# Another order for the expert items of a mixture-of-experts layer, worked out on the chip

**Profile.** One profiled execution on the slowest core, in us unless ns is written; L12 is line 12 of the kernel. 1 busy time (PEld: TensorE's weight loads), 2 busy tenths in 40 slices (PEclk: granted clock), 3 DMA queues, 4 the chain that ended last, 5 costly groups with the idle time before them and its releaser, 6 DMA issues.

```text
span 1582.3 us, 29140 instructions
## 1 busy us (share of the span) xinstructions
PE 1451.6 (92%) x10620; PEld 804.0 (51%) x10621; DVE 481.4 (30%) x1227; ACT 425.0 (27%) x668; POOL 301.6 (19%) x202
## 2 busy tenths in 40 slices
PE   5999998999997899999989999999999999889997
PEld 5999886688796333333433443343334433223442
DVE  5296366400124313212222222223222222212221
ACT  5433446322222122121122222122222212121222
POOL 5453254455511010010000001000100000100001
PEclk9999999899997899999999999999999999989999
DMA  7223112223428899999999999999999999999996
GB/s 209 83 80 107 54 54 67 73 93 101 166 74 346 319 352 393 407 401 413 400 393 392 388 371 387 399 397 401 402 400 396 385 387 400 402 398 397 398 393 224
DMA packets 122152, 470.68 MB, mean 297 GB/s; under 512 B 12614, under 2 KB 47954, under 8 KB 89288
## 3 DMA queue, kind: packets, MB, share of 16 engines
q1 hardware_dynamic: 113688, 452.97, 73.1%
q0 software_dynamic: 7392, 17.27, 4.6%
q10 hardware_dynamic: 1040, 0.00, 0.0%
HBM read 459.11 MB, written 17.96 MB: 302 GB/s over the span
## 4 chain that ended last, share of the span: by engine, by line
PE 62%; DMA 22%; DVE 9%; issue 4%; ACT 2%; POOL 1%; POOLq 1%; ACTq 0%; SPq 0%; DVEq 0%
PE bank L1623 21%; DMA ring<-in_w_gate_up 13%; PE bank L1651 10%; PE bank L1336 7%; PE bank L1337 6%; PE bank L1338 6%; DMA y_acc<-work,idx 5%; PE bank L1658 4%; DMA work<-hf_rows,idx_next 3%; PE bank L1636 2%; PE bank L1595 1%; DVE work L1266 1%; PE bank L1567 1%; PE bank L1419 1%; PE bank L1633 1%
## 5 line engine op out<-in xcount | busy, mean ns | idle before, releaser
L1623 PE MATMUL bank<-ring,work 128*32 128x512 f32 (+2 forms) x3968 | 592.7, 602 | 35.9 <-DMA ring<-in_w_gate_up 20.7
L1623 PEld LDWEIGHTS bank<-ring,work 128*32 128x32 f32 (+2 forms) x3968 | 171.8, 119 | 395.4 <-issue 345.8
L1651 PE MATMUL bank<-ring,work 128*32 128x256 f32 (+1 forms) x2160 | 166.9, 456 | 12.2 <-DVE work L1286 8.0
L891 ACT COPY work<-bank 128x512 f32<-128x512 f32 x64 | 37.5, 586 | 483.4 <-PE bank L1623 483.4
L1251 DVE COPY sc<-sc 128x2 f32<-128x2 f32 x32 | 5.4, 169 | 435.7 <-POOLq L657 435.7
L1658 PE MATMUL bank<-ring,work 128*64 128x512 f32 (+1 forms) x544 | 137.5, 612 | 0.0
L1651 PEld LDWEIGHTS bank<-ring,work 128*32 128x32 f32 x2160 | 89.6, 111 | 85.5 <-issue 30.4
L1336 PE MATMUL bank<-buf_s,h_high 128*128 128x256 f32 x384 | 113.1, 295 | 5.2 <-ACT ring L714 2.5
L1337 PE MATMUL bank<-buf_s,h_high 128*128 128x256 f32 x384 | 110.6, 288 | 0.0
L1338 PE MATMUL bank<-buf_s,h_low 128*128 128x256 f32 x384 | 110.4, 287 | 0.0
L648 POOL DMA_INDIRECT y_acc<-work,idx x16 | 23.4, 1460 | 414.4 <-issue 414.4
(11 more groups left out here) (301 smaller groups left out, 1946.4 us busy)
## 6 DMA issues: line engine op xcount, KB each, us to landing
ring<-in_w_gate_up SPq DMA_DIRECT2D x256, 1024.0 KB, 19.2
ring<-in_w_down SPq DMA_DIRECT2D x128, 1024.0 KB, 19.6
ring<-in_w_in SPq DMA_DIRECT2D x23, 1024.0 KB, 5.1
work<-in_x SPq DMA_DIRECT2D x8, 512.0 KB, 6.5
ring<-in_w_out SPq DMA_DIRECT2D x4, 1024.0 KB, 4.9
ring<-in_w_branch_b SPq DMA_DIRECT2D x4, 768.0 KB, 4.3
ring<-in_w_branch_a SPq DMA_DIRECT2D x4, 768.0 KB, 4.3
hf_rows<-work SPq DMA_DIRECT2D x4, 512.0 KB, 9.3
```

Of the source, the lines that this page charges most:

```text
L891: ae.copy(gu_tok[:, r, :], bank[:, r, :]).then_inc(gu_out_a, 1)
L1623: ins = pe.matmul(bank[rows, b, :], xgT[:, k, slots], ring[:, k, cols * BW:(cols + 1) * BW], start=(k == 0), stop=(k == KD - 1))
L1651: ins = pe.matmul(y_bank[c * QW:(c + 1) * QW, to:to + n], act[:, j, tile * QW:(tile + 1) * QW], ring[:, s, at + col:at + col + n], start=( ...
```

**Starting point.**

| what | value |
|---|---|
| median of 3 runs | 1587.38 us (1585.0 to 1588.3) |
| the profiled execution: its own time, its span | 1584.0 us, 1582.3 us |
| TensorE busy, share of the span | 1451.6 us, 92% |
| VectorE, ScalarE, GpSimd busy | 481.4, 425.0, 301.6 us |
| mean granted TensorE clock | 0.969 |
| weights of the experts, issues of 1 MB each | 256 (gate_up) and 128 (down), 19.2 and 19.6 us from issue to landing |
| gathers of rows, median to landing | 7.7 us (33 issues) |
| adds into `y_acc`, median to landing | 8.8 us (31 issues) |
| first product of the expert loop starts at | 514.07 us |
| the last item's output is scaled at | 1572.31 us |
| groups of adds for narrow items (GpSimd L643), for the others (L648) | 15, 16 |

**Reference program.**

```python
def moe_block(x, ...):
    hf = rms_norm(x, norm2_g).reshape(T, D)                  # T = 512, D = 1024
    logits = hf @ w_router + b_router                        # 32 experts
    top_v, top_e = lax.top_k(logits, 4)
    gates = softmax(top_v)
    # for each expert e, over the tokens that chose it (64 on average):
    gu = rows @ w_gate_up[e] + b_gate_up[e]                  # 1024 x 2048 weights
    gate, up = min(gu[:, :1024], 7), clip(gu[:, 1024:], -7, 7)
    act = (up + 1) * gate * sigmoid(1.702 * gate)
    y = act @ w_down[e] + b_down[e]                          # 1024 x 1024 weights
    # x + the sum over its 4 experts of gate * y
```

**Patch.** The list gets a full sort. Each item has a key, 64 times its number of tokens minus its place in the old list (so all keys differ); item 0 gets a very large key and unused places very small ones. TensorE spreads the keys over all partitions (a product of ones with the keys on a diagonal), VectorE counts the larger keys (the rank) and turns the rank into the new place, and a matrix `order` takes the place of `swap`. With 32 items the places are:

| place | item |
|---|---|
| 0 | expert 0, as before |
| 1, 3, ..., 25 | ranks 28, 27, ..., 16, narrowest first (rank 1 is the largest): narrow |
| 2, 4, ..., 26 | ranks 14, 13, ..., 2, growing: wide |
| 27, 28 | ranks 15 and 1: one wide item, then the one of up to 128 tokens |
| 29, 30, 31 | the three smallest |

The work on `swap` by GpSimd goes away, and with it four operations of VectorE. In their place stand seven small operations of VectorE ahead of `place_rows(0, ...)`, two at the key, one wait for TensorE, and nine after it. TensorE no longer waits for the list ahead of the first transposes of `xg_tok`, but behind them.

```diff
+    FIRST = 2.0 ** 17
+    SMALL_LAST = 3
...
-            pool.wait_ge(ends_ready, 1)
...
-            pool.tensor_scalar(swap, slots_iota[:, 0:64], swaps[:, 1:2], None, ALU.is_equal).then_inc(swap_ready, 1)
...
-            step(ve.scalar_tensor_tensor(out=cmpn, in0=cnt, scalar=-2.0 * E, in1=minus_e, op0=ALU.mult, op1=ALU.add))
-            step(ve.max(out=meta_sum, in_=cmpn))
-            step(ve.scalar_tensor_tensor(out=cmpe, in0=cmpn, scalar=meta_sum[:, 0:1], in1=ends, op0=ALU.is_equal,
-                                         op1=ALU.mult))
-            ve.tensor_reduce(tiny[:, 8:9], cmpe, AX_X, ALU.add).then_inc(ends_ready, 1)
+            count = ends[:, E - 1:E]
+            middle, half, jump, key_add, key = (tiny[:, c:c + 1] for c in (7, 8, 9, 10, 11))
+            step(ve.tensor_scalar(key_add, pcol[:, 0:1], count, -2.0 * FIRST, ALU.is_ge, ALU.mult))
+            step(ve.tensor_tensor(key_add, key_add, pcol[:, 3:4], ALU.add))
+            step(ve.tensor_scalar(middle, count, -float(SMALL_LAST), None, ALU.add))
+            step(ve.tensor_scalar(half, middle, 0.5, -0.25, ALU.mult, ALU.add))
+            step(ve.tensor_scalar(half, half, ROUND, None, ALU.add))
+            step(ve.tensor_scalar(half, half, -ROUND, None, ALU.add))
+            step(ve.tensor_scalar(jump, half, 2.0, -1.0, ALU.mult, ALU.add))
...
+            step(ve.scalar_tensor_tensor(out=key, in0=tiny[:, 3:4], scalar=float(MI), in1=key_add,
+                                         op0=ALU.mult, op1=ALU.add))
+            ve.tensor_scalar(keys, ident[:, 0:MI], key, None, ALU.mult).then_inc(key_ready, 1)
...
-            ve.tensor_copy(meta[:, 3:4], ends[:, E - 1:E]).then_inc(meta_ready, 1)
+            step(ve.tensor_copy(meta[:, 3:4], count))
+
+            rank, twice, at, small = (tiny[:, c:c + 1] for c in (12, 14, 15, 8))
+            ve.wait_ge(key_spread, 1)
+            step(ve.tensor_scalar(order, bank[:, 5, 0:MI], -0.5, key, ALU.add, ALU.is_gt))
+            step(ve.tensor_reduce(rank, order, AX_X, ALU.add))
+            step(ve.scalar_tensor_tensor(out=twice, in0=rank, scalar=2.0, in1=middle, op0=ALU.mult, op1=ALU.subtract))
+            ve.scalar_tensor_tensor(out=small, in0=rank, scalar=middle, in1=rank, op0=ALU.is_ge, op1=ALU.mult)
+            ve.tensor_scalar(at, twice, pcol[:, 5:6], pcol[:, 4:5], ALU.mult, ALU.add)
+            step(ve.tensor_scalar(twice, twice, 0.0, jump, ALU.is_gt, ALU.mult))
+            step(ve.tensor_tensor(at, at, twice, ALU.add))
+            step(ve.tensor_tensor(at, at, small, ALU.max))
+            ve.tensor_scalar(order, slots_iota[:, 0:MI], at, None, ALU.is_equal).then_inc(meta_ready, 1)
             ve.wait_ge(metarow_done, 1)
...
-            pe.wait_ge(swap_ready, 1)
+            pe.wait_ge(key_ready, 1)
+            pe.matmul(bank[:, 5, 0:MI], ones[:, :], keys, start=True, stop=True).then_inc(key_spread, 1)
             pe.wait_ge(meta_ready, 1)
             for c in range(4):
-                ins = pe.matmul(bank[0:1, 6, c * MI:(c + 1) * MI], meta[:, c:c + 1], swap, start=True, stop=True)
+                ins = pe.matmul(bank[0:1, 5, c * MI:(c + 1) * MI], meta[:, c:c + 1], order, start=True, stop=True)
             ins.then_inc(metarow_done, 1)
-            pe.wait_ge(meta_loaded, 1)
...
             transpose_x(2, 0)
             transpose_x(2, 1)
+            pe.wait_ge(meta_loaded, 1)
```

More of the change, by code:

```diff
@@ L172, in hybrid_layer @@
         dist = pt[:, 0:P].bitcast(I32)
+        MI = 64
         slots_iota, slots_twice = pt[:, 0:T], pt[:, T:T + P]
-        minus_e = pt[:, T + P:T + P + E]
-        swap = pt[:, T + P + E:T + P + E + 64]
-        swaps = pt[:, T + P + 96:T + P + 104]
+        order = pt[:, T + P:T + P + MI]
+        keys = pt[:, T + P + MI:T + 2 * P]
         halves = pt[:, T + 2 * P:T + 3 * P]
@@ L206, in hybrid_layer @@
         iota_e = sb("iota_e", [P, E])
-        pcol = sb("pcol", [P, 3])
+        pcol = sb("pcol", [P, 6])
         tiny = sb("tiny", [P, 16])
-        MI = 64
         meta_i = sb("meta_i", [1, 4 * MI], I32)[:, :]
@@ L241, in hybrid_layer @@
         pair_sum = scf[:, 1408:1408 + 2 * TT * E].rearrange("p (t k e) -> p t k e", t=TT, k=2)
-        meta_sum = scf[:, 1664:1664 + 8]
         bank = ctx.enter_context(nc.psum_tensor("bank", [P, 8, 512], F32))
@@ L305, in hybrid_layer @@
         gu_out_a, gu_out_b, gu_t = sem("gate_up_out_a"), sem("gate_up_out_b"), sem("gate_up_transposed")
-        ends_ready, swap_ready = sem("ends_ready"), sem("swap_ready")
+        key_ready, key_spread = sem("key_ready"), sem("key_spread")
         gates_ready, gatesT_t, gatesT_e, bsum_done, bsum_read, bias_added = (
@@ L594, in _ @@
                       allow_small_or_imprecise_dtypes=True)
-            pool.iota(minus_e, pattern=[[-1, E]], base=0, channel_multiplier=0,
-                      allow_small_or_imprecise_dtypes=True)
+            step(pool.iota(pcol[:, 3:4], pattern=[[1, 1]], base=0, channel_multiplier=-1,
+                           allow_small_or_imprecise_dtypes=True))
+            step(pool.memset(pcol[:, 4:5], 1.0))
+            pool.memset(pcol[0:1, 3:4], FIRST)
+            step(pool.memset(pcol[:, 5:6], -1.0))
+            pool.memset(pcol[0:1, 4:5], 0.0)
+            pool.memset(pcol[0:1, 5:6], 0.0)
             pool.iota(aux[:, :, :, 0], pattern=[[P, TT], [0, E]], base=1, channel_multiplier=1,
                       allow_small_or_imprecise_dtypes=True).then_inc(consts2, 1)
-            pool.wait_ge(consts2, 1)
-            pool.memset(minus_e[:, 0:1], NEG).then_inc(consts2, 1)
             pool.wait_ge(out_done, len(OUT_ORDER))
@@ L1162, in _ @@
             step(ve.reciprocal(gsum, gsum))
-            ve.wait_ge(consts2, 2)
+            ve.wait_ge(consts2, 1)
             ve.tensor_tensor(aux[:, :, :, 1], masked, gsum.unsqueeze(2).to_broadcast([P, TT, E]),
@@ L1216, in _ @@
                                          op0=ALU.mult, op1=ALU.add))
-            ve.tensor_copy(meta[:, 3:4], ends[:, E - 1:E]).then_inc(meta_ready, 1)
+            step(ve.tensor_copy(meta[:, 3:4], count))
[10 more added lines that the diff above has]
+            ve.tensor_scalar(order, slots_iota[:, 0:MI], at, None, ALU.is_equal).then_inc(meta_ready, 1)
             ve.wait_ge(metarow_done, 1)
-            ve.tensor_copy(meta_i, bank[0:1, 6, 0:4 * MI]).then_inc(meta_loaded, 1)
+            ve.tensor_copy(meta_i, bank[0:1, 5, 0:4 * MI]).then_inc(meta_loaded, 1)
             ve.wait_ge(meta_loaded, 1)
```

**Predicted.** Expert loop bound by weights at about 400 GB/s and, close by, TensorE with the row chain. 10 to 14 us gain, less 4 us for both limits and 0.7 us for the list, gave about 8 us less: 1579 us (1571 to 1588).

**Outcome.** Slower: a run takes 0.53% more time than it did.

| what | before | after |
|---|---|---|
| median of 12 runs | 1586.76 us (1581.63 to 1591.31) | 1595.76 us (1587.73 to 1603.31) |
| ratio to before, 95% interval | | 1.0053 (1.0031 to 1.0076) |
| the profiled execution: its own time, its span | 1584.0 us, 1582.3 us | 1597.71 us, 1596.0 us |
| first product of the expert loop | 514.07 us | 514.30 us |
| first item's output is scaled at | 558.0 us | 559.9 us |

A forecast was written before the change was run, and what follows sets the result against it.

The forecast's parts named there:

- 10 to 14 us were there to gain from alternation: Expert loop: alternating wide and narrow items could give back 10 to 14 us of its 1058 us.
- a narrow and a wide item together at 64.5 us: Expert loop: each of 13 pairs takes 64.5 us, chosen between 37.0 + 25.1 and 65.9 us.
- the sum of 1044 us: Expert loop by items: about 44, 13 pairs at 64.5, then 37.0, 44.9, 29 and twice 25 us make 1044 us.
- pauses of the weights cost 10 us: Sixteenth to thirty-ninth slice: weight loads' shortfalls against 400 GB/s add up to 10 us, which alternation can give back.
- the 65.5 us a pair: Expert loop: the weights' own pace is about 65.5 us for a narrow and a wide item.
- The allowance of 4 us for two limits biting in turn: Expert loop: 4 us taken off the gain, as a pair is near the weights' pace and each limit bites in turn.
- making the list costs 0.7 us: Ahead of the loop: longer list making costs 0.7 us, most of it hidden behind the first gather and its transposes.
- the tail behind the last product stays as it is: Kernel end: the tail behind the last product stays unchanged.
- The way to the other side: Expert loop: add and gather hold narrow items behind wide ones; pairs 66 or 67 us, 20 to 32 us more, about 1595 us.
- The chance of 0.14 for slower: Whole kernel: chance of 0.14 for slower, beside 0.70 for faster and 0.16 for the same.

**Why the prediction was wrong.**

**That 10 to 14 us were there to gain from alternation: wrong.** The kernel went from 1586.8 to 1595.8 us, and not to 1579 us. The main cause is that strict alternation puts 13 of 16 narrow items between two wide ones, where their length is set by rows and not by products: scaling a wide output, adding its 96 rows, making the next row numbers and gathering 96 rows run one after another under a full DMA queue. Such an item took 30.5 us on average, where one that waits for nothing takes about 25 us: on average 2.7 us went into waiting for the gathered rows of the next item, 1.6 us into waiting for VectorE, which had waited for the add, and 0.9 us into products at a lower clock behind those waits. Two tests show it. With the gather freed from the add, the same order took 1585.0 us, without one wait for gathered rows; with two narrow and two wide items in turn, so that one narrow item and not 13 stands between two wide ones, the kernel took 1587.9 us and the waits for gathered rows fell from 35.9 to 14.4 us.

**The step that failed: a narrow and a wide item together at 64.5 us.** The prediction took a value between 62.1 us (a wide item among wide ones and a narrow one whose weights were there) and 65.9 us (the one pair that the trace had with a wide item on both sides). Only the second was a measurement of the pattern that the change makes, so it should have stood for all 13; the 25.1 us narrow item was the last one of the kernel, behind which nothing is gathered under load. Even 65.9 us was a little short for a whole row of such pairs: the add in that pair took 8.1 us, where the 13 adds of the change took 8.9 to 9.3 us; and 1.7 us of it came from a lower clock, without which it would have been 64.2 us. Measured, the 13 pairs took 1421.7 - 559.9 = 861.8 us, 66.3 us each (35.8 the wide item, 30.5 the narrow one), 23 us more than in the sum. The first item was 1.6 us and the last five together 1.9 us longer than reckoned; the sum of 1044 us became 1070 us.

**That pauses of the weights cost 10 us, and that keeping them busy gives it back: wrong as a term.** The change did take away what TensorE had waited for weights, 20.7 us, but the waits for gathered rows and for VectorE grew by 35.8 us. Nor did this order run at the 65.5 us a pair that the prediction gave the weights. With the gather freed from the add, pairs settled at 66.2 to 67.4 us (66.8 on average) with TensorE waiting for weights; why it is more than 65.5 us, no run separates. So the two limits, 66.3 us by the row chain and 66.8 us by the weights, both lie above the 64.5 us of the sum, and even the freed kernel was only level with the one before (0.9985, 0.9968 to 1.0002). The change itself never waited for weights. That fits these two figures, though it was not tested: 13 pairs that are 0.5 us too fast use up 6 to 7 us of the lead that a full ring gives.

**The allowance of 4 us for two limits biting in turn: too small by far,** since it was put on top of a pair that was itself too short.

**That making the list costs 0.7 us: too small.** With the new list work but the old order the kernel took 1589.5 us, 1.0020 times the time before (1.0007 to 1.0034), about 3 us. That kernel does a few operations more than the change, so the change should pay no more than that. In the traces the first product of the loop starts 0.2 us later, and the first item takes 1.7 us longer.

**That the tail behind the last product stays as it is: nearly.** It grew from 10.0 to 11.5 us. The last item now takes 24.3 us, less than the add of the item ahead, the last gather and the copy of 2 MB into the output, which run in line beside it; the last write waits for them.

**The way to the other side was the right one.** The prediction named it: a narrow item behind a wide one is held by the add and the gather, the pair grows to 66 or 67 us, and the time is about 1595 us. That this fell on the measured 1595.8 us is in part luck: 1579 us and the 20 to 32 us that it names for such pairs make 1599 to 1611 us, since the 1579 us still hold the 4 us set aside. The chance of 0.14 for slower was too low against the only measured pair of that kind, which already stood at 65.9 us.

**A part nobody forecast is TensorE's clock, but it is not what makes the change slower.** In 5 of the 13 narrow items between wide ones the products behind the wait ran at the lower of the two levels of the granted clock for a while. This adds 1.7 to 3.2 us to each, 11 us in this execution. The kernel before loses at least as much, mostly in gate and up products behind waits for weights: those products were busy for 592.7 us before and 581.7 us after. From the first scaling to the last, for the same 7144 matmuls (us, busy time and count of PE, granted clock, DMA share, GB/s), in the kernel before and the kernel after:

```profile
557.96:1572.31 1014.35, 946.30 (x7144) 0.98 1.01 392
...
559.89:1584.50 1024.61, 943.32 (x7144) 0.99 1.00 388
```

TensorE was busy for 3 us less and idle for 81.3 us in place of 68.1 us. The clock goes with the spread within a kernel: the change's 12 runs spread over 15.6 us, from 1587.7 us at a mean granted clock of 0.974 to 1603.3 us at 0.964, and 33 runs of the kernel before from 1580.8 us at 0.974 to 1594.1 us at 0.962. At mean granted clocks from 0.969 to 0.971 the kernel before took 1583.2 to 1590.1 us and the change 1590.4 to 1599.1 us.

**What to carry to other kernels.**

Before reordering items, list for each pair of neighbours what the trace charges for it, and price the new order with the neighbours that it makes, even where the trace has but one example; a mean over items of one class hides that a narrow item costs 24 to 34 us by what stands beside it. A stream that pauses is worth something only if its consumer waits for it later. When the loads and a latency chain stand within one per cent of each other (here 66.8 and 66.3 us a pair, over 60.9 us for a pair that waits for neither), evening out one shows the other; taking the gather out from behind an unrelated add gave 4 to 11 us, the orders that were tried gave none.

**What the runs showed of the hardware.**

A wait of about 2.6 us can cost TensorE its full clock, but does so only sometimes. Two narrow items of the same execution of the kernel after, windows around their last transposes and products (us, busy time and count of PE, granted clock, DMA share, GB/s):

```profile
1050.70:1056.90 6.20, 6.20 (x28) 0.72 1.02 420
...
1117.80:1122.30 4.50, 4.50 (x28) 1.00 1.02 421
```

and their products in the timeline of TensorE:

```profile
1050.70 0.87 PE L1608 MATMUL bank<-ident,work 96*128 96x96 f32 x8 [2.59 <-DMA work<-hf_rows,idx_next]
1051.51 5.35 PE L1672 MATMUL bank<-ring,work 128*64 128x512 f32 x16
```

```profile
1117.78 0.87 PE L1608 MATMUL bank<-ident,work 96*128 96x96 f32 x8 [2.66 <-DMA work<-hf_rows,idx_next]
1118.58 3.65 PE L1672 MATMUL bank<-ring,work 128*64 128x512 f32 x16
```

Behind 2.59 us of idle time the 16 products took 5.35 us at a mean granted clock of 0.72, that is partly at 1.2 and partly at 2.4 GHz; behind 2.66 us, in the same place of the loop, they took 3.65 us at the full 2.4 GHz. The length of the wait does not tell which it will be. With half of the weights' bytes the waits of the 13 narrow items between wide ones were 1.8 us or less, and none of these items had slow products. The Trainium skill, in "TensorE: Matmul & The Clock Gate", section "What's actually happening", says that the throttled state is the default and that activity releases it; the trace agrees in so far as each of the six falls behind the first item of this execution came after idle time of TensorE, of 2.4 to 3.5 us.

A gather does not stand behind the whole queue of weights. In the kernel before a weight load took 19.2 us from issue to landing and in the kernel after 11.9 us, yet the gathers on GpSimd's queue landed in 7.7 and 7.8 us (medians), those of 96 rows that TensorE waited for between two wide items of the kernel after in 8.5 to 9.2 us. With the weights' bytes halved the latter took 6.7 to 7.9 us, and weight loads of half the size 5.4 us. The Trainium skill, in "DMA: Bandwidth & Descriptors", section "Queues, rings and completion order", says that each DMA engine takes turns between the queues that have work for it, packet by packet; these numbers agree, since the gather shares the engines' time with the weights and is not made to wait for all of them.
